# Attention of a hybrid decoder layer: the two KV groups as half-size tiles of TensorE, units taken in pairs, small transposes in TensorE's gaps, and a changed first gather and output store

**Profile.** How to read it: one execution, slowest core, us unless ns; L and a number is a source line. 1 busy time by engine, 2 the same in 40 slices (tenths; PEclk the granted TensorE clock), 3 DMA queues, 4 the chain that set the end, 5 groups by cost and what they waited for, 6 DMA issues and landing times.

```text
span 1692.6 us, 26157 instructions
## 1 busy us (share of the span) xinstructions
PE 1358.8 (80%) x10701; PEld 881.2 (52%) x10701; DVE 586.7 (35%) x1090; ACT 509.3 (30%) x832; POOL 604.8 (36%) x468
## 2 busy tenths in 40 slices
PE   7999999999999999997776666667575666666675
PEld 7998887888887788863322222222222222222222
DVE  1461334457647533115323131222323231322222
ACT  5543554543463466443111110101011110101010
POOL 5876976687897898850000000000000000000000
PEclk9999999999999999998989887888889897888887
DMA  9844554544455499857999999999999999999996
GB/s 323 232 151 150 199 175 162 174 162 149 149 190 186 133 313 314 339 204 335 421 434 433 432 433 429 431 432 434 433 432 431 431 431 432 434 433 432 431 431 255
DMA packets 98133, 546.81 MB, mean 323 GB/s; under 512 B 20068, under 2 KB 22680, under 8 KB 84632
## 3 DMA queue, kind: packets, MB, share of 16 engines
q1 hardware_dynamic: 97816, 545.93, 80.2%
q10 hardware_dynamic: 256, 0.03, 0.0%
HBM read 537.53 MB, written 8.39 MB: 323 GB/s over the span
## 4 chain that ended last, share of the span: by engine, by line
PE 51%; DMA 41%; DVE 4%; issue 1%; ACT 1%; POOL 1%; SPq 0%; DVEq 0%; ACTq 0%
DMA ring<-in_w_gate_up 41%; PE pj L490 25%; PE px L1741 11%; PE pj L498 8%; PE px L1215 1%; POOL wr L454 1%; DVE st L1229 1%; DVE zb L1181 1%; PE px L1008 1%; PE pj L1762 1%; DVE wbuf L1150 1%; PE px L938 1%; PE px L640 1%; PE px L811 0%; ACT wbuf L1165 0%
## 5 line engine op out<-in xcount | busy, mean ns | idle before, releaser
L454 POOL TENSOR_TENSOR wr<-ring,wr 128x512 fp32r<-128x512 f32 (+1 forms) x458 | 601.0, 1338 | 141.5 <-ACT wr L449 136.0
L1741 PE MATMUL px<-ring,xt 128*32 128x256 f32 x4032 | 305.4, 465 | 219.5 <-DMA ring<-in_w_gate_up 208.8
L490 PE MATMUL pj<-wr,hr 128*128 128x512 f32 x1920 | 452.8, 393 | 0.8 <-issue 0.6
L490 PEld LDWEIGHTS pj<-wr,hr 128*128 128x128 f32 x1920 | 355.9, 188 | 77.9 <-issue 3.9
L449 ACT ACTIVATE wr<-ring 128x512 fp32r<-128x512 f32 (+1 forms) x464 | 278.1, 621 | 231.5 <-PE pj L490 166.0
L1741 PEld LDWEIGHTS px<-ring,xt 128*32 128x32 f32 x4032 | 143.9, 129 | 390.4 <-DMA ring<-in_w_gate_up 257.8
L1635 ACT ACTIVATE xg<-pj 128x512 f32<-128x512 f32 x33 | 19.7, 597 | 611.4 <-PE pj L1694 610.1
L1762 PE MATMUL pj<-ring,act_t 128*32 128x512 f32 x1024 | 143.6, 712 | 51.0 <-DVE act_t L1912 49.2
L1920 DVE TENSOR_TENSOR x_sb<-x_sb,px 128x512 f32<-128x512 f32 x128 | 84.7, 683 | 178.7 <-PE px L1719 178.7
L498 PE MATMUL pj<-hr,wr 128*128 128x256 f32 x1104 | 139.3, 287 | 4.1 <-POOL wr L454 2.7
L1906 DVE COPY gu<-px 128x256 f32<-128x256 f32 x32 | 13.6, 425 | 369.8 <-PE px L1741 369.8
(11 more groups left out here) (341 smaller groups left out, 973.0 us busy)
## 6 DMA issues: line engine op xcount, KB each, us to landing
ring<-in_w_gate_up SPq DMA_DIRECT2D x60, 4096.0 KB, 23.6
ring<-in_w_down SPq DMA_DIRECT2D x31, 4096.0 KB, 23.5
ring<-in_w_in SPq DMA_DIRECT2D x41, 2048.0 KB, 7.5
ring<-in_w_out SPq DMA_DIRECT2D x8, 2048.0 KB, 9.3
ring<-in_w_gate_up SPq DMA_DIRECT2D x6, 2048.0 KB, 7.8
ring<-in_w_branch SPq DMA_DIRECT2D x8, 1024.0 KB, 7.0
gsb<-gates_d SPq DMA_DIRECT2D x12, 512.0 KB, 7.0
ring<-in_w_branch SPq DMA_DIRECT2D x8, 512.0 KB, 6.8
```

Of the source, the lines that this page charges most:

```text
L454: e.tensor_tensor(half(lo), src, half(hi).bitcast(F32), ALU.subtract).then_inc(S(done), 1)
L490: mm = pe.matmul(bank[:, tt * 512:(tt + 1) * 512], a_(ah, tt), wu[wh], start=first and n == 0, stop=last and n == 2)
L1741: mm = pe.matmul(px[1][c * 32:(c + 1) * 32, 0:256], xt[:, j, s_ * 32:(s_ + 1) * 32], cols[:, :, c % 2 * 2:c % 2 * 2 + 2], start=s_ == 0 an ...
```

**Starting point.**

| stretch (us) | TensorE busy | VectorE | ScalarE | GpSimd | granted clock | DMA share |
|---|---|---|---|---|---|---|
| 0 to 20 | 10.76 | 3.30 | 7.01 | 6.59 | 1.00 | 0.84 |
| 40 to 100 | 60.00 | 28.68 | 30.66 | 48.66 | 1.00 | 0.74 |
| 220 to 340, attention | 119.63 | 49.93 | 60.25 | 84.10 | 1.00 | 0.48 |
| 380 to 500 | 117.49 | 76.28 | 57.44 | 102.07 | 1.00 | 0.45 |
| 640 to 700 | 60.00 | 16.86 | 33.53 | 52.53 | 1.00 | 0.93 |
| 760 to 772, router | 5.67 | 8.58 | 10.64 | 0.00 | 0.72 | 0.54 |

**Task.**

```python
sb = einsum('bgrqd,bgqkd->bgrqk', qb, kb) * scale - m * dist      # selected
pb = softmax(where(dist >= 0, sb, NEG)); o_slc = pb @ vb
sw = einsum('bgrcqd,bgckd->bgrcqk', qw, kbw) * scale - m * dist   # window
pw = softmax(where(mask_w, sw, NEG));    o_win = pw @ vbw
o = gates[0] * o_cmp + gates[1] * o_slc + gates[2] * o_win
```

**Modification.** The zero padding goes: `kz` and `vz` hold both groups densely, and the scores of group 0 and 1 are two matmuls with 64 contraction rows each, into two PSUM banks, each over both branches' keys; the products with the values are 64-column matmuls into the two halves of one bank. The softmax takes both branches at once (8 pair units instead of 16), the last scaling is one broadcast multiply, and the schedule moves to pair positions. TensorE gets 11 and 10 extra transposes around its first real ones and 24 before the ranks of the router. The last router logits wait for their rows in two steps. The first gather reads x in x's own order and ScalarE reorders in its copy. The second output tile goes out in two stores instead of four.

```diff
-    kz = at("kz", [P, 2, KV, T], o)
+    kz = at("kz", [P, 2, T], o)
+    sb1 = at("sb1", [P, 2, 1024], o + 2 * K)
-    vz = at("vz", [P, TT, 2, KV, P], o)
+    vz = at("vz", [P, TT, 2, P], o)
...
-    sb = at("sb", [P, 2, KV, T], o)
+    sb0 = at("sb0", [P, 2, KV * T], o)
...
+    SOFT = 3
...
     def r_logit_pe(pe, c):
         pe.wait_ge(S("router_in"), 80)
-        pe.wait_ge(S("r_hi"), V("r_hi") + 4 * c + 4)
+        pe.wait_ge(S("r_hi"), V("r_hi") + 4 * c + (4 if c < 3 else 2))
         for kt in range(4 * c, 4 * c + 4):
+            if kt == KT - 2:
+                pe.wait_ge(S("r_hi"), V("r_hi") + KT)
             mm = pe.matmul(px[3][0:NROUTE, 0:T], wro[:, kt, :], h2t[:, kt, :], start=kt == 0, stop=kt == KT - 1)
         if c == 3:
             mm.then_inc(S("r_logit"), 1)
+
+    def stay_busy(pe, n):
+
+        for _ in range(n):
+            pe.transpose(pj[1][:, 0:P], C("ident"), C("ident"))
...
-            for g in range(KV):
-                r = slice(g * HD, (g + 1) * HD)
-                dve.scalar_tensor_tensor(kz[r, ty, g, :], pn[r, 6 + 2 * ty, :], ngain[r, 2 + ty:3 + ty], rr[r, 4 + ty, :], ALU.mult, ALU.mult).then_inc(S("nsa_qk"), 1)
-        dve.wait_ge(S("nsa_qk"), V("nsa_qk") + 5)
+            dve.scalar_tensor_tensor(kz[:, ty, :], pn[:, 6 + 2 * ty, :], ngain[:, 2 + ty:3 + ty], rr[:, 4 + ty, :], ALU.mult, ALU.mult).then_inc(S("nsa_qk"), 1)
...
-        pool.memset(kz[:], 0.0).then_inc(S("nsa_z"), 1)
-        pool.memset(vz[:], 0.0).then_inc(S("nsa_z"), 1)
         pool.memset(kcz[:], 0.0).then_inc(S("nsa_z"), 1)
-        pool.wait_ge(S("nsa_z"), 3)
+        pool.wait_ge(S("nsa_z"), 1)
...
-        for g in range(KV):
-            c = slice(g * HD, (g + 1) * HD)
-            link(dve.tensor_copy(vz[:, :, :, g, c].rearrange("p k y c -> p y k c"), v4[:, :, :, c]))
+        link(dve.tensor_copy(vz[:].rearrange("p k y c -> p y k c"), v4))
...
+    AN = NAU // 2
+
+    def sbv(n):
+
+        t_ = sb0[:] if n % 2 == 0 else sb1[:, :, 0:KV * T]
+        return t_.rearrange("p y (g k) -> p y g k", g=KV)
+
+    def att_scores(pe, n):
+        tt, i, _ = AU[2 * n]
         nk = P * (tt + 1)
-        if m == 0:
+        if n == 0:
             pe.wait_ge(S("cmp_sub"), V("cmp_sub") + 1)
             pe.wait_ge(S("cmp_ms"), V("cmp_ms") + 1)
-        if m >= 2:
-            pe.wait_ge(S("att_s"), 2 * (m - 1))
-        pe.matmul(px[m % 2][:, 0:2 * nk].rearrange("p (g k) -> p g k", g=2), pn[:, i, tt * P:(tt + 1) * P], kz[:, ty, :, 0:nk], start=True, stop=True).then_inc(S("att_scores"), 1)
-
-    def att_soft1(dve, link, m):
-        tt, i, ty = AU[m]
+        else:
+            pe.wait_ge(S("att_s"), 2 * n)
+        for g in range(KV):
+            r = slice(g * HD, (g + 1) * HD)
+            mm = pe.matmul(px[g][:, 0:2 * nk].rearrange("p (y k) -> p y k", y=2), pn[r, i, tt * P:(tt + 1) * P], kz[r, :, 0:nk], start=True, stop=True)
+        mm.then_inc(S("att_scores"), 1)
+
+    def att_soft1(dve, link, n):
+        tt, i, _ = AU[2 * n]
         nk = P * (tt + 1)
-        dve.wait_ge(S("att_scores"), m + 1)
-        if m >= 2:
-            dve.wait_ge(S("att_turned"), m - 1)
-        dist = C(f"dist{tt}")
+        dve.wait_ge(S("att_scores"), n + 1)
+        if n >= 2:
+            dve.wait_ge(S("att_turned"), 2 * n - 2)
+        dist = over(C(f"dist{tt}"), 1, [P, 2, nk])
         for g in range(KV):
-            dve.scalar_tensor_tensor(sb[:, m % 2, g, 0:nk], dist, -SLOPES[g * 4 + i], px[m % 2][:, g * nk:(g + 1) * nk], ALU.mult, ALU.add).then_inc(S("att_s"), 1)
-        dve.wait_ge(S("att_s"), 2 * (m + 1))
-        dve.tensor_reduce(am[:, m % 2, 0:2], sb[:, m % 2, :, 0:nk], AX.X, ALU.max, negate=True).then_inc(S("att_max"), 1)
-
-    def att_exp(act, m):
-        tt, i, ty = AU[m]
+            dve.scalar_tensor_tensor(sbv(n)[:, :, g, 0:nk], dist, -SLOPES[g * 4 + i], px[g][:, 0:2 * nk].rearrange("p (y k) -> p y k", y=2), ALU.mult, ALU.add).then_inc(S("att_s"), 1)
+        dve.wait_ge(S("att_s"), 2 * (n + 1))
+        dve.tensor_reduce(am[:, n % 2, 0, :].rearrange("p (y g) -> p y g", y=2), sbv(n)[:, :, :, 0:nk], AX.X, ALU.max, negate=True).then_inc(S("att_max"), 1)
+
+    def att_exp(act, n):
+        tt, i, _ = AU[2 * n]
         nk = P * (tt + 1)
-        act.wait_ge(S("att_max"), m + 1)
-        for g in range(KV):
-            act.activation(sb[:, m % 2, g, 0:nk], sb[:, m % 2, g, 0:nk], ACT.Exp, bias=am[:, m % 2, g:g + 1],
-                           accum_out=am[:, m % 2, 2 + g:3 + g]).then_inc(S("att_exp"), 1)
-
-    def att_soft2(dve, link, m):
-        tt, i, ty = AU[m]
+        act.wait_ge(S("att_max"), n + 1)
+        for ty in range(2):
+            for g in range(KV):
+                at_ = 2 * ty + g
+                act.activation(sbv(n)[:, ty, g, 0:nk], sbv(n)[:, ty, g, 0:nk], ACT.Exp, bias=am[:, n % 2, 0, at_:at_ + 1],
+                               accum_out=am[:, n % 2, 1, at_:at_ + 1]).then_inc(S("att_exp"), 1)
+
+    def att_soft2(dve, link, n):
+        tt, i, _ = AU[2 * n]
         nk = P * (tt + 1)
-        dve.wait_ge(S("att_exp"), 2 * (m + 1))
-        link(dve.reciprocal(am[:, m % 2, 4:6], am[:, m % 2, 2:4]))
-        g0 = 8 * (1 + ty) + i
-        link(dve.tensor_tensor(am[:, m % 2, 6:8], am[:, m % 2, 4:6], gate[:, tt, g0:g0 + 5:4], ALU.mult))
-        for g in range(KV):
-            dve.tensor_scalar(sb[:, m % 2, g, 0:nk], sb[:, m % 2, g, 0:nk], am[:, m % 2, 6 + g:7 + g], None, ALU.mult).then_inc(S("att_p"), 1)
+        dve.wait_ge(S("att_exp"), 4 * (n + 1))
+        link(dve.reciprocal(am[:, n % 2, 2, :], am[:, n % 2, 1, :]))
+        g3 = gate[:, tt, 8:24].rearrange("p (y g i) -> p y g i", y=2, g=KV)[:, :, :, i]
+        link(dve.tensor_tensor(am[:, n % 2, 3, :].rearrange("p (y g) -> p y g", y=2), am[:, n % 2, 2, :].rearrange("p (y g) -> p y g", y=2), g3, ALU.mult))
+        p3 = sbv(n)[:, :, :, 0:nk]
+        dve.tensor_tensor(p3, p3, am[:, n % 2, 3, :].rearrange("p (y g) -> p y g", y=2).unsqueeze(3).to_broadcast([P, 2, KV, nk]), ALU.mult).then_inc(S("att_p"), 1)

     def att_turn(pe, m):
         tt, i, ty = AU[m]
-        pe.wait_ge(S("att_p"), 2 * (m + 1))
+        pe.wait_ge(S("att_p"), m // 2 + 1)
         if m == 0:
             pe.wait_ge(S("cmp_ptc"), V("cmp_ptc") + 1)
         if m >= 1:
             pe.wait_ge(S("att_pt"), m)
         for g in range(KV):
             for kt in range(tt + 1):
-                mm = pe.transpose(px[2][:, (g * 2 + kt) * P:(g * 2 + kt + 1) * P], sb[:, m % 2, g, kt * P:(kt + 1) * P], C("ident"))
+                mm = pe.transpose(px[2][:, (g * 2 + kt) * P:(g * 2 + kt + 1) * P], sbv(m // 2)[:, ty, g, kt * P:(kt + 1) * P], C("ident"))
         mm.then_inc(S("att_turned"), 1)

     def att_pt(dve, link, m):
...
-        for g in range(KV):
-            for kt in range(tt + 1):
-                mm = pe.matmul(dst, vz[:, kt, ty, g, :], pt[:, g * 2 + kt, :], start=False,
-                               stop=ty == 1 and g == 1 and kt == tt)
+        for kt in range(tt + 1):
+            for g in range(KV):
+                r = slice(g * HD, (g + 1) * HD)
+                mm = pe.matmul(px[3][r, 0:P], vz[:, kt, ty, r], pt[:, g * 2 + kt, :], start=False,
+                               stop=ty == 1 and kt == tt)
         mm.then_inc(S("att_pv"), 1)
...
-    for m in range(NAU + 4):
-        pos = AT0 + 2 * m
-        if m < NAU:
-            put("pe", pos, att_scores, m)
-            put("dve", pos, att_soft1, m)
-            put("act", pos + LAG, att_exp, m)
-        if 1 <= m <= NAU:
-            put("dve", pos, att_soft2, m - 1)
-        if 2 <= m < NAU + 2:
-            put("pe", pos, att_turn, m - 2)
-            put("dve", pos, att_pt, m - 2)
-        if 3 <= m < NAU + 3:
-            put("pe", pos, att_pv, m - 3)
-            if (m - 3) % 2 == 1:
-                put("act", pos + LAG, att_out_act, (m - 3) // 2)
-                put("dve", pos + 1, att_out_dve, (m - 3) // 2)
+    for n in range(AN):
+        pos = AT0 + 4 * n
+        put("pe", pos, att_scores, n)
+        put("dve", pos, att_soft1, n)
+        put("act", pos + LAG, att_exp, n)
+        put("dve", pos + SOFT, att_soft2, n)
+        for ty in range(2):
+            m = 2 * n + ty
+            put("pe", pos + SOFT + 1 + 2 * ty, att_turn, m)
+            put("dve", pos + SOFT + 1 + 2 * ty, att_pt, m)
+            put("pe", pos + SOFT + 3 + 2 * ty, att_pv, m)
+        put("act", pos + SOFT + 5 + LAG, att_out_act, n)
+        put("dve", pos + SOFT + 6, att_out_dve, n)

...
-        for c in range(4):
-            if c:
-                sp.wait_ge(S("summed"), (nov + NE) * 8 + (5 + c))
-            sp.dma_start(ov[:, 1, c * 512:(c + 1) * 512], x_sb[:, 1, c * 512:(c + 1) * 512]).then_inc(S("out_done"), 16)
-        sp.wait_ge(S("out_done"), 80)
+        for c in range(2):
+            sp.wait_ge(S("summed"), (nov + NE) * 8 + (6 + 2 * c))
+            sp.dma_start(ov[:, 1, c * 1024:(c + 1) * 1024], x_sb[:, 1, c * 1024:(c + 1) * 1024]).then_inc(S("out_done"), 16)
```

(50 more changed lines are left out.)

**Predicted.** TensorE was taken to bound the kernel where the change acts, DMA the expert stage; 9.5 + 2.0 + 3.0 = 14.5 us off 1694.6 gave 1680.1, predicted as 1680.5 us, range 1676 to 1687.

**Effect.** Run time stayed within half a per cent, down by 0.42%.

The changed kernel takes 1688.01 us (median of 5 runs, 1687.05 to 1689.38), against 1694.63 us before (median of 5 runs, 1692.22 to 1696.65). The ratio is 0.9958, 95% interval 0.9945 to 0.9970: faster by 6.6 us, where 14.1 were forecast. The profiled spans are 1686.8 and 1692.6 us.

A forecast was written before the change was run, and what follows sets the result against it.

The forecast's parts named there:

- attention: Attention stretch: groups side by side let matmul pairs overlap, 5.0 us off the scores and 4.5 off the value products, 9.5 us.
- the start: First projection unit: warmed by the extra transposes it should run as a later one, 2.88 us instead of 5.00, saving 2.0 us.
- the router: Router ahead of the expert stage: faster gather 1.5 us, earlier logits 0.9, rank products and transposes 0.6, together 3.0 us.
- The way to the other side: Attention: two-group tiles do not overlap, TensorE waits about 1 us for VectorE in each of 8 pairs; 1698 us, slower 0.02.
- The example that the forecast leaned on: Expert products: 121 records of 256 columns, four tiles across, in 7.57 us, 63 ns each, taken as showing that tiles overlap.
- logits and ranks together: Router: earlier logits give 0.9 us, rank products and transposes 0.6 us.
- the gather: Router's first gather: 16 records at the later gather's pace take 2.4 us instead of 3.92, saving 1.5 us.
- Stores: Output stores at the kernel's end: they move 2 MB either way, so 0 us.

**Why the prediction was wrong.**

The forecast was 1680.5 us (1676 to 1687), by 9.5 us from attention, 2.0 from the start and 3.0 from the router. The kernel went from 1694.63 to 1688.01 us. In the two profiled executions, 5.8 us apart, attention gave 2.7, the start 1.7 and the router -0.8; the other 2.2 came nearly all behind the router and can be chance.

**Attention, the step that failed: 9.5 us forecast, 2.7 measured.** The forecast took nearly the whole halved matmul time of tiles that overlap and priced nothing at their borders. The overlap is real. In the changed kernel value products (attention weights by values) with one pair of 128-column matmuls take 0.37 us and with two pairs 0.59; the difference, 0.22, is what one full-width matmul of this size took. Scores of 256 and 512 columns take 0.63 and 1.06 us, a difference of 0.43 for 256 columns more. What is left when the work is taken off is a constant: 0.15 us for the value products, 0.20 for the scores. It is paid again on the way out: the transposes behind value products, the same work as before, rose by 0.15 us (0.22 to 0.37), and a projection unit behind scores by 0.19. There are 16 groups of value products and 8 of scores, and behind the last value products no TensorE work waits, so that is 16 x 0.15 + 15 x 0.15 + 8 x (0.20 + 0.19) = 7.8 us, of 10.5 that full overlap saves (5.15 on the scores, 5.35 on the value products). The rest, 2.7, is what the traces show between the first scores and the first product behind attention: 145.69 us before, 142.95 after, 145.67 with the old attention put back into the changed kernel.

The main cause of the small gain is thus the cost of changing TensorE between full-size and tiled work 48 times: it took back 7.8 of 10.5 us. The way to the other side that the forecast named, tiles that do not overlap and a TensorE that waits for VectorE's doubled steps, did not come: the tiles overlap, and in the attention stretch of the changed kernel's chain TensorE waits for nobody. That it is the change of form and not the transposes or their new input layout, two edits show. With the transposes moved ahead of the value products they fell back to 0.22 us and the projection unit behind the value products rose from 5.49 to 5.68. With the value products alone at full width again the transposes fell back too, to 0.22 and 0.44, and attention became only 0.85 us longer, though the products themselves cost 3.0 more. In the trace the weight loads of each group after a change start together with its matmuls, after 0.17 us or more without a load, where before they started while earlier matmuls ran. Whether the time is the draining of the array or the weight load that can't be hidden (the trace's mean load is 0.14 us for transposes and 0.19 for projection units, as long as the cost in front of each) is not told apart. The Trainium skill, page TensorEngine Tiling (Array Packing), section Key Properties, says that a change of tiling mode, not merely of tile, drains TensorE; the trace agrees that such a change costs, 0.15 to 0.20 us each here, also between two different tilings.

The example that the forecast leaned on, the first expert's products with 63 ns per record in four tiles, was right about overlap but could not show this price: there some 120 records run in one form for 7.6 us, while here a tiled group is 0.2 to 0.9 us of work between two changes.

**Start: 2.0 us forecast, 1.7 measured, but not in every execution.** Behind the extra transposes the first unit took 3.11 us where it had taken 5.00. The forecast put this to a warm clock; that is likely but not shown, as the granted clock reads 1.00 from 0 to 20 us in both traces, also where the matmuls of the first unit ran at 6 or 7 records per us and not at 10 or 11. TensorE then had to wait for data: the second weight slot landed only at 22.87 us, so that its first unit started at 25.02 after an idle 0.34 us. More speed here would have given nothing, and what is gained hangs on that DMA. All seven traces with these transposes can be measured against the kernel before at the first attention scores: the changed kernel and three variants of it led by 1.7 us, the one with the old attention by 1.5, and the two in which more transposes stood around the router by 0.2 and -1.5, because the slot landed at 24.3 us. In the last of these TensorE waited 2.03 us for it, the granted clock fell to 0.62 in the stretch from 28 to 32 us, and the unit took 4.50 us (the last line is of that kernel).

```profile
8.97 2.17 PE L700 MATMUL pj<-cb 128*128 128x128 f32 x10
11.21 3.11 PE L500 MATMUL pj<-hr,wr 128*128 128x256 f32 x24
...
25.02 3.11 PE L500 MATMUL pj<-hr,wr 128*128 128x256 f32 x24 [0.34 <-POOL wr L456]
...
26.47 4.50 PE L500 MATMUL pj<-hr,wr 128*128 128x256 f32 x24 [2.03 <-POOL wr L456]
```

**Router: 3.0 us forecast, 0.8 lost in this execution.** The pieces came in part: logits and ranks together brought the gather 0.9 us earlier where 1.5 were forecast, and the gather took 2.77 us instead of 3.9 where 2.4 were forecast. But two limits stood behind them. ScalarE still had 8.03 us of row copies and 1.5 of an exponential ahead of the first rows, so these started 14.2 us after the last projection unit (15.3 before), 0.9 after the gather was ready. And the clock, held up by the extra transposes to about 762 us, was at half until 772; the first expert, which had met a full clock before, released its first weights 3.7 us after its start and not 2.1. With TensorE kept busy there by more transposes the clock stayed at full, the release came after 2.1 us again and the DMA restarted 18.4 us after the last projection unit; with ScalarE's second copy moved back as well it restarted after 17.3 us, against 20.4 in the changed kernel and 19.6 before. The Trainium skill, page TensorE: Matmul & The Clock Gate, section What's actually happening, calls the throttled state the default, which activity releases; the trace agrees (granted clock 0.50 in the stretch with 0.97 us of work in 2, back at 1.00 from 772 us, when TensorE had worked without a gap since 768, and 1.00 throughout with the gaps filled). In five executions with this router the restart came between 18.3 and 20.4 us, so against the 19.6 of the one trace before the router's part is worth nothing that can be counted on.

**Stores: nothing forecast, nothing found.** The tail behind the last addition was 6.3 us before and 5.1 after, but with four stores put back it was 5.4, and two kernels with three stores had 6.8. The expert stage adds its own spread: from the restart of the DMA to the last three additions the eight traces took 906.5 to 910.3 us (910.1 before, 909.2 after). So about 2 of the 6.6 us are not owed to a named part of the change. The range of 1676 to 1687 was too narrow above: it had no place for a main term that shrinks to less than a third.

**What to carry to other kernels.**

Before small matmuls are packed as tiles, count how often TensorE changes between full-size and tiled work, and put 0.15 to 0.20 us on each change, in and out; the saving per group must exceed both. Groups of 0.4 to 1.1 us between full-width work earned little here; by the same prices the tiles in one long stretch would earn nearly all, which no run here tried. When a step on the way to a late start is made faster, look at what else that start waits for (here ScalarE's queue, then VectorE's, and a clock that falls in the idle time that is left).

**What the runs showed of the hardware.**

- A change of TensorE's tiling costs 0.15 us with 128x64 tiles and transposes around it, 0.19 to 0.20 with 64x128 tiles or into a projection unit; the cost does not depend on the size of the group.
- The clock's fall has no fixed place: with the same router instructions the granted clock fell 11.5 us after the last projection unit in one trace and some 15 us after it in another, and the first expert began at full clock in one trace (restart after 18.3 us) and at half in others (about 20 us).
- A stretch bound by TensorE repeats closely from one execution to the next (attention 142.94 to 142.98 us in four traces), the DMA-bound expert stage does not (906.5 to 910.3 us in eight).
